# Bias tables of a neighbourhood attention: another order in memory, six pieces instead of eight, two of them loaded earlier

### Which function is being tuned?

```python
mod = silu(c) @ w_ada + b_ada                 # shift1, scale1, gate1, shift2, scale2, gate2
h   = rmsnorm(x, norm1_w) * (1 + scale1) + shift1
q, k, v, u, g_a, g_b = split(h @ w_in + b_in)
q, k = rmsnorm(q per head, q_norm_w), rmsnorm(k per head, k_norm_w)
scores = einsum(q_row, k_window) * scale + rpb[head, row offset, column offset]
y_na = (softmax(scores) @ v_window) @ w_na_out
y_fn = real(fft2(u)) @ w_fn_out + b_fn_out
x = x + gate1 * ((sigmoid(g_a) * y_na + sigmoid(g_b) * y_fn) @ w_o)
h2 = rmsnorm(x, norm2_w) * (1 + scale2) + shift2
x = x + gate2 * (square(relu(h2 @ w_mlp_in)) @ w_mlp_out)
```

### What does the change do?

The tables are ordered by kind first and head second, and loaded in six pieces of 2560 entries (four heads of one kind each). The joint weight tile becomes two tiles, q and k at 14 KB and v and u at 30 KB of the arena, each loaded in eight transfers of 1024 columns, v and u first. Pieces 0 and 1 (kind 0) load once the last product with the weights of q and k is done, while v and Fourier products run; pieces 2 to 5 wait for the last product as before. ScalarE takes the exponentials of pieces 0 and 1 ahead of the attention, and those of pieces 2 to 5 in items 3, 4, 10 and 11. The host's table function writes the new order.

```diff
--- before.py
+++ after.py
@@ -118,7 +118,8 @@
         modblk = V(202 * KB, [128, 512], F32)
         tmpd2 = V(204 * KB, [128, 4, 128], F32)

-        Wqkvu = V(14 * KB, [128, 8, 2048], BF16)
+        Wqk = V(14 * KB, [128, 8, 1024], BF16)
+        Wvu = V(30 * KB, [128, 8, 1024], BF16)
         qT = V(46 * KB, [128, 4, 2048], BF16)
         kT = V(62 * KB, [128, 4, 2304], BF16)
         Vaug = V(80 * KB, [128, 18, 8, 65], BF16)
@@ -137,7 +138,7 @@
         sq = [V(199 * KB + i * KB, [128, 512], BF16) for i in range(3)]
         rstd = [V(202 * KB + i * 2 * KB, [128, 512], F32) for i in range(2)]

-        btab = V(14 * KB, [128, 8, 3, 640], BF16)
+        btab = V(14 * KB, [128, 3, 8, 640], BF16)
         btab_v = btab.rearrange("p a b c -> p (a b c)")
         attT = V(163 * KB, [128, 4, 2048], BF16)
         NSB = 3
@@ -189,9 +190,10 @@
         d_constp = sem("d_constp")
         d_gate = sem("d_gate")
         d_wada = [sem(f"d_wadabuf{i}") for i in range(3)]
-        d_W = sem("d_W")
+        d_Wvu = sem("d_Wvu")
+        d_Wqk = sem("d_Wqk")
         d_x = [sem(f"d_x{i}") for i in range(2)]
-        d_btab = [sem(f"d_btab{i}") for i in range(8)]
+        d_btab = [sem(f"d_btab{i}") for i in range(6)]
         d_wada2 = sem("d_wada2")
         d_gate2 = sem("d_gate2")
         d_bu = sem("d_bu")
@@ -370,7 +372,9 @@
                     b += 1
                 elif kind in ("u", "q", "k", "v", "f"):
                     if p == 0:
-                        e.wait_ge(d_W, 128)
+                        e.wait_ge(d_Wvu, 128)
+                    if p == 1:
+                        e.wait_ge(d_Wqk, 128)
                     if Sx < 9 and Sx not in seen:
                         seen.add(Sx)
                         n_seen += n_tiles(Sx)
@@ -384,21 +388,21 @@
                         ins = e.matmul(ps, lhsT=f1[:, 2 + half, :], rhs=u_oth[:, cg, :], start=False, stop=True)
                     elif kind == "v" and Sx == 9:
                         for kc in range(8):
-                            ins = e.matmul(ps, lhsT=hT_rp[:, kc, :, idx], rhs=Wqkvu[:, kc, 1024:1536],
+                            ins = e.matmul(ps, lhsT=hT_rp[:, kc, :, idx], rhs=Wvu[:, kc, 0:512],
                                            start=(kc == 0), stop=(kc == 7))
                     elif kind == "u":
                         for kc in range(8):
                             ins = e.matmul(ps, lhsT=hts(Sx)[:, kc, idx * 128:(idx + 1) * 128],
-                                           rhs=Wqkvu[:, kc, 1536:2048], start=(kc == 0), stop=(kc == 7))
+                                           rhs=Wvu[:, kc, 512:1024], start=(kc == 0), stop=(kc == 7))
                     elif kind == "v":
                         for kc in range(8):
                             ins = e.matmul(ps, lhsT=hts(Sx)[:, kc, idx * 128:(idx + 1) * 128],
-                                           rhs=Wqkvu[:, kc, 1024:1536], start=(kc == 0), stop=(kc == 7))
+                                           rhs=Wvu[:, kc, 0:512], start=(kc == 0), stop=(kc == 7))
                     else:
                         c0 = {"q": 0, "k": 512}[kind] + idx * 128
                         n = 256 if Sx == 8 else 512
                         for kc in range(8):
-                            ins = e.matmul(ps[:, 0:n], lhsT=Wqkvu[:, kc, c0:c0 + 128], rhs=hts(Sx)[:, kc, 0:n],
+                            ins = e.matmul(ps[:, 0:n], lhsT=Wqk[:, kc, c0:c0 + 128], rhs=hts(Sx)[:, kc, 0:n],
                                            start=(kc == 0), stop=(kc == 7))
                     ins.then_inc(s_proj_mm, 1)
                     p += 1
@@ -640,10 +644,13 @@
                     e.activation(out=r, in_=r, func=AF.Exp, scale=-0.5).then_inc(s_rstd, 1)
                     q2 += 1

-            for i in range(8):
+            def exp_bias(i):
                 e.wait_ge(d_btab[i], 16)
-                e.activation(out=btab_v[:, i * 1920:(i + 1) * 1920], in_=btab_v[:, i * 1920:(i + 1) * 1920],
+                e.activation(out=btab_v[:, i * 2560:(i + 1) * 2560], in_=btab_v[:, i * 2560:(i + 1) * 2560],
                              func=AF.Exp).then_inc(s_ebias, 1)
+
+            exp_bias(0)
+            exp_bias(1)
             e.wait_ge(s_hT, 34)
             e.wait_ge(s_proj_mm, N_PROJ)

@@ -659,6 +666,8 @@
             for it in range(N_IT):
                 if it + 2 < N_IT:
                     exp_scores(it + 2)
+                if it in (3, 4, 10, 11):
+                    exp_bias({3: 2, 4: 3, 10: 4, 11: 5}[it])
                 if it % 14 == 10 and it // 14 < 8:
                     m = it // 14
                     if (4 + m) // 2 not in (2, 5):
@@ -825,12 +834,12 @@

             def weigh(j):
                 lp, h = ITEMS[j]
-                if j < 8:
-                    e.wait_ge(s_ebias, h + 1)
+                if lp < 3:
+                    e.wait_ge(s_ebias, 2 * lp + h // 4 + 1)
                 e.wait_ge(s_exp, j + 1)
                 if j >= NSB:
                     e.wait_ge(s_PV, j - NSB + 1)
-                e.tensor_tensor(out=Pb[j % NSB], in0=tmpS[j % NSB], in1=btab[:, h, min(lp, 2), :],
+                e.tensor_tensor(out=Pb[j % NSB], in0=tmpS[j % NSB], in1=btab[:, min(lp, 2), h, :],
                                 op=ALU.mult).then_inc(s_P, 1)

             def att_bias(lp):
@@ -978,12 +987,16 @@
                     e.wait_ge(s_ada_mm, nb - 2)
                 e.dma_start(out=wada_buf[nb % 3], in_=wada_v[:, :, nb * 512:(nb + 1) * 512]).then_inc(d_wada[nb % 3], 16)
             for kc in range(8):
-                e.dma_start(out=Wqkvu[:, kc, :], in_=win_v[:, kc, 0:2048]).then_inc(d_W, 16)
-
-            e.wait_ge(s_proj_mm, N_PROJ)
-            for i in range(8):
-                e.dma_start(out=btab_v[:, i * 1920:(i + 1) * 1920],
-                            in_=btab_d[:, i * 1920:(i + 1) * 1920]).then_inc(d_btab[i], 16)
+                e.dma_start(out=Wvu[:, kc, :], in_=win_v[:, kc, 1024:2048]).then_inc(d_Wvu, 16)
+            for kc in range(8):
+                e.dma_start(out=Wqk[:, kc, :], in_=win_v[:, kc, 0:1024]).then_inc(d_Wqk, 16)
+
+            e.wait_ge(s_proj_mm, PROJ_END[8])
+            for i in range(6):
+                if i == 2:
+                    e.wait_ge(s_proj_mm, N_PROJ)
+                e.dma_start(out=btab_v[:, i * 2560:(i + 1) * 2560],
+                            in_=btab_d[:, i * 2560:(i + 1) * 2560]).then_inc(d_btab[i], 16)
             e.wait_ge(s_qk, 36)
             e.wait_ge(s_bones, 36)
             for m in range(8):
...
```

More of the change, by code:

```diff
@@ L1150, in _bias_tables @@
     R = _rows(hf)
-    tab = np.full((128, 8, 3, 640), NEG, np.float32)
+    tab = np.full((128, 3, 8, 640), NEG, np.float32)
     qcol = kcol = _cols()
@@ L1170, in _bias_tables @@
                     blk = np.where(colok[None], vals, NEG).astype(np.float32)
-                    tab[a::2, :, kind, jj * 128 + e:jj * 128 + 128:2] = blk.transpose(1, 0, 2)
+                    tab[a::2, kind, :, jj * 128 + e:jj * 128 + 128:2] = blk.transpose(1, 0, 2)
     return np.ascontiguousarray(tab.reshape(128, 8 * 3 * 640))
```

### Where does the old version spend its time?

The page is one execution under the profiler, slowest core; times in us unless marked ns, Lnnn a source line. Parts: engine busy times, 40 slices in busy tenths (PEclk is TensorE's granted clock), DMA queues, the critical chain, the costliest instruction groups (busy, mean ns, idle before and its releaser), DMA issues.

```text
span 1400.3 us, 17166 instructions; the slowest of 8 cores (1391.9 to 1400.3 us)
## 1 busy us (share of the span) xinstructions
PE 1099.4 (79%) x5860; PEld 529.1 (38%) x5860; DVE 648.3 (46%) x792; ACT 444.3 (32%) x723; POOL 179.6 (13%) x150
## 2 busy tenths in 40 slices
PE   1255656575780778787499998969999999999998
PEld 0022322232440545455144443434444444444443
DVE  0257666767560556657122222893333333333333
ACT  0245454545103544444122222652111111211120
POOL 2000000000010000001033333226012211400000
PEclk9577867686995565656799999989999999999999
DMA  9911212120149442435700003747031221200112
GB/s 142 188 64 46 75 45 76 43 78 31 25 109 224 72 59 33 61 44 90 139 30 31 30 1 87 215 150 163 18 60 49 72 35 32 84 1 1 60 61 121
DMA packets 44948, 103.20 MB, mean 74 GB/s; under 512 B 5312, under 2 KB 22080, under 8 KB 44224
## 3 DMA queue, kind: packets, MB, share of 16 engines
q0 software_dynamic: 22176, 36.57, 17.6%
q1 hardware_dynamic: 22688, 65.54, 14.4%
HBM read 125.04 MB, written 12.58 MB: 98 GB/s over the span
## 4 chain that ended last, share of the span: by engine, by line
PE 64%; DMA 10%; issue 10%; DVE 9%; ACT 6%; DVEq 0%; POOL 0%; SPq 0%; ACTq 0%; POOLq 0%
PE ps_all L572 16%; PE ps_all L590 16%; PE ps_all L391 4%; PE ps_all L518 4%; PE ps_all L521 4%; PE ps_all L426 4%; DMA arena<-x 4%; DMA arena<-btab 3%; PE ps_all L450 2%; PE ps_all L401 2%; PE ps_all L387 2%; PE ps_all L527 2%; PE ps_all L524 2%; PE ps_all L463 2%; DVE arena L803 2%
## 5 line engine op out<-in xcount | busy, mean ns | idle before, releaser
L572 PE MATMUL ps_all<-arena 128*128 128x512 bf16 x1024 | 231.7, 380 | 4.0 <-DVE arena L931 2.6
L590 PE MATMUL ps_all<-arena 128*128 128x512 bf16 x1024 | 223.5, 379 | 0.0
L725 ACT ACTIVATE arena<-ps_all 128x512 f32<-128x512 f32 x128 | 76.4, 597 | 352.4 <-PE ps_all L572 351.6
L955 DVE SCALAR_TENSOR_TENSOR arena<-ps_all,arena 128x512 bf16<-128x512 f32 x128 | 88.5, 691 | 145.5 <-ACT arena L725 145.5
L572 PEld LDWEIGHTS ps_all<-arena 128*128 128x128 bf16 x1024 | 94.5, 97 | 138.7 <-issue 41.1
L590 PEld LDWEIGHTS ps_all<-arena 128*128 128x128 bf16 x1024 | 100.2, 98 | 120.8
L968 DVE TENSOR_TENSOR arena<-ps_all,arena 128x1024 f32<-128x1024 f32 x64 | 78.4, 1224 | 140.0 <-PE ps_all L590 140.0
L654 ACT ACTIVATE arena<-ps_all 128x640 bf16<-128x640 f32 x128 | 89.4, 704 | 87.2 <-PE ps_all L426 76.9
L426 PE MATMUL ps_all<-arena 64*128 64x128 bf16 x640 | 82.7, 285 | 43.5 <-ACT arena L654 41.8
L818 DVE SCALAR_TENSOR_TENSOR arena<-arena 128x512 bf16<-128x512 f32 (+1 forms) x36 | 81.0, 2293 | 55.9 <-ACT arena L640 55.9
L833 DVE TENSOR_TENSOR arena<-arena 128x640 bf16<-128x640 bf16 x128 | 63.8, 511 | 91.1 <-ACT arena L654 89.2
(11 more groups left out here) (111 smaller groups left out, 1239.7 us busy)
## 6 DMA issues: line engine op xcount, KB each, us to landing
arena<-x SPq DMA_DIRECT2D x50, 512.0 KB, 3.6
arena<-w SPq DMA_DIRECT2D x32, 512.0 KB, 4.0
arena<-w_ada POOLq DMA_DIRECT2D x12, 1024.0 KB, 10.6
arena<-w_in POOLq DMA_DIRECT2D x16, 512.0 KB, 20.5
arena<-w POOLq DMA_DIRECT2D x32, 256.0 KB, 9.9
out<-arena SPq DMA_DIRECT2D x16, 512.0 KB, 2.7
fscr<-arena SPq DMA_DIRECT2D x64, 64.0 KB, 2.0
arena<-fscr SPq DMA_DIRECT2D x4, 1024.0 KB, 19.9
```

The lines of the kernel that those rows point to most:

```text
L572: ins = e.matmul(bank(f % 2), lhsT=W1q[qt % 2][:, kc, fc * 128:(fc + 1) * 128], rhs=h2T[:, kc, tb * 512:(tb + 1) * 512], start=(kc == 0), ...
L590: ins = e.matmul(PS[2 + n % 2][:, half * 512:(half + 1) * 512], lhsT=aTq[i % 2][:, fc, tl * 128:(tl + 1) * 128], rhs=W2q[qt % 2][:, fc, ha ...
L955: e.scalar_tensor_tensor(out=aTq[i % 2][:, fc, :], in0=bank(f % 2), scalar=0.0, in1=sqf[f % 2], op0=ALU.is_gt, op1=ALU.mult).then_inc(s_aT, 1)
```

### What were the times without the change?

| what | value |
|---|---|
| time, median of 3 runs | 1405.63 us (1402.45 to 1424.79) |
| the profiled execution's own time, and its span | 1401.82 us, 1400.3 us |
| spans of the 8 cores | 1391.9 to 1400.3 us |
| TensorE matmul busy | 1099.4 us, 79% |
| VectorE busy | 648.3 us, 46% |
| ScalarE busy | 444.3 us, 32% |
| chain that ended last | TensorE 64%, DMA 10% (3% of all: bias tables), issue 10%, VectorE 9%, ScalarE 6% |

### What happened to the run time?

Run time went down by 0.87%.

The changed kernel took 1392.45 us (median of four runs), the kernel before 1404.34 us beside it: a ratio of 0.9913 (95% interval 0.9885 to 0.9941), so about 12 us are won. The forecast was 1387 us.

The account below looks back on a forecast made before the run. TensorE's 41.20 us wait for bias pieces goes, but the first adaLN block, landing near 449 us, limits the gain: its products start about 20 us earlier. The sum, 1405.6 less about 19, gave 1387 us, range 1373 to 1398.

Parts of the forecast that it names:

- The early start: Handover from input projections to attention: with pieces 0 and 1 loaded early, attention can start at about 416 us, not 457.38.
- what two pieces less are worth in the queue: GpSimd's queue ahead of the first adaLN block: two of six new pieces gone, about 16 us, block lands near 449 us.
- the gain if the scratch transfers took part of the freed bandwidth: At the first adaLN block's products: Fourier scratch transfers share the engines, so products start 12 us earlier instead of 20.
- the sum: Whole kernel: everything behind the attention shifts with the block's products, so the time is 1405.6 less about 19 us.
- The opening: Weight loads at the kernel's start: the same bytes in twice as many transfers, claimed neutral.
- the strongest way to no gain: Kernel's start: sixteen smaller weight transfers delay first x tiles and products by some 20 us, giving 1408 us.
- The exponentials inside the loop: Attention's item loop: the other four bias exponentials, 2.4 us each, fall where ScalarE has slack.

### Why was the prediction right in kind and too large in size?

**The main cause.** The change wins 12 us of 1404 because the first adaLN block of the attention's eleventh item lands earlier, not because the attention starts earlier. GpSimd's queue loads that block behind the bias pieces that are issued after the last product; the change takes two of the six pieces (1280 of 3840 KB as written) out of that stretch. Means over the cores: the attention's first product with v moves by 38.8 us (457.9 to 419.1 us), the block's products by 13.5 us (469.7 to 456.2 us), the span by 12.4 us. From the block's products to the end it takes between 925 and 928 us in the kernel before, the changed one and four variants of them, so what the block gains is what the kernel gains.

**The early start was right and was not the gain.** The prediction said that attention starts near 416 us, runs ten items and then waits. It does: TensorE waits 18.86 us for the block on the slowest core. With pieces 0 and 1 loaded late again, in the new order and with the exponentials inside the item loop, the attention still started 25.6 us earlier than before the change, but the kernel took 1402.0 us: the block waited behind six pieces and its products started at 466.3 us. With the block loaded ahead of pieces 2 to 5 instead, the wait vanished and the kernel took 1373.3 us. These two runs change only when GpSimd's queue issues its loads, and in which order, and the changed kernel's time lies between theirs.

**The step that failed in size: what two pieces less are worth in the queue.** The prediction priced them at 16 us, the time that the last 2.67 old pieces had taken; it named 12 us as the gain if the scratch transfers took part of the freed bandwidth, and gave that less weight. Two kernels that differ in this alone measure the term: with pieces 0 and 1 loaded late again the block's products start at 466.3 us and the kernel takes 1402.0 us, in the changed kernel 456.2 us and 1392.5 us. So two pieces less are worth about 10 us, not 16. Against the kernel before, the last product stands 1.4 us later, and a little less is left: the block is issued at 419.2 us and lands 45.2 us later before the change (means of the cores), at 418.6 us and 37.5 us later after it: it lands 8.4 us earlier, not 16. The other 5 us of the 13.5 are the slack by which TensorE used to come later than the block (464.4 us landed, 469.7 us used), which the sum did contain. The 16 us had been read in a stretch in which four scratch loads of 1 MB ran beside the pieces. Ahead of those loads the trace of the kernel before has a lower price (slowest core; line 645 takes the exponential of a piece once it is there, 1081 loads the scratch):

```profile
420.22 1.80 ACT L645 ACTIVATE arena<-arena 128x1920 bf16<-128x1920 bf16 x1 [46.31 <-DMA arena<-btab]
424.68 1.80 ACT L645 ACTIVATE arena<-arena 128x1920 bf16<-128x1920 bf16 x1 [2.65 <-DMA arena<-btab]
427.65 2.43 SPq L1081 DMA_DIRECT2D arena<-fscr  x4
428.54 1.80 ACT L645 ACTIVATE arena<-arena 128x1920 bf16<-128x1920 bf16 x1 [2.06 <-DMA arena<-btab]
```

Two old pieces took 8.3 us there, so an estimate for 2.67 is 11 us. In the changed kernel the exponentials of pieces 2 and 3 start 5.2 us apart (426.16 and 431.34 us), which makes 10.4 us for two. Taking pieces away doesn't take the scratch loads away: they then run beside pieces 4 and 5 and the block itself, and on the slowest core of either kernel the last of them has landed before the block (by 456.5 of 464.7 us before, by 458.3 of 458.5 us after). So their cost stays, and what goes is the price of two pieces without them. This reading is argued from the rows; no run has all six pieces ahead of the block and the scratch loads held back. On the slowest core of the changed kernel they are issued at 437.83 us (windows of that core: window, length, busy time and instructions of PE, PEld, DVE, ACT and POOL, granted clock, DMA share, GB/s):

```profile
432.00:438.00 6.00, 2.36 (x23) 1.75 (x24) 2.65 (x8) 4.27 (x5) 0.00 (x0) 0.50 1.03 175
438.00:459.00 21.00, 2.14 (x21) 1.37 (x19) 1.24 (x3) 3.63 (x3) 0.00 (x0) 0.50 1.01 275
```

The DMA share is 1 on both sides of 438 us, but the bytes moved rise from 175 to 275 GB/s when the scratch loads come in: here a share of 1 doesn't say that no more bytes can be moved. That the scratch loads come in at the block's cost all the same is shown by holding them back until the blocks' products, together with the 0.5 MB behind them, with nothing changed in GpSimd's queue: the block landed after 26.0 us on that kernel's slowest core, instead of 38.6 us, and the kernel took 1380.4 us, 12 us less than the changed one. The Trainium skill, in DMA: Bandwidth & Descriptors, section Rules for kernel authors, says that spreading transfers over issuing engines gains no bandwidth because all run on the same 16 DMA engines and interleave; that run agrees as to the sharing, and the rise in GB/s between loads of two kinds (the pieces are converted on the way, the scratch isn't) neither confirms nor refutes the rest.

**The opening was right to be left out, nearly.** Sixteen weight transfers instead of eight were called neutral, and a loss of some 20 us there was the strongest way to no gain. The weights in halves alone took 1405.3 us beside 1405.4 us of the kernel before (ratio 0.9994 to 1.0015). Up to 2 us could hide in that interval; in the traces the last product stands 1.4 us later, a delay that the 13.5 us at the block already contain, and one execution each doesn't show that it comes from the opening.

**The exponentials inside the loop** were said to fall into ScalarE's slack, and the trace of the changed kernel shows no cost at the end: those of pieces 2 and 3 made ScalarE wait 2.04 and 2.26 us for their data, all before the longer wait of the eleventh item.

### What carries over to other kernels?

When a wait goes, look in the same queue for what stood behind it and by how little it used to come in time: a wait of 41 us hid a block that landed only 5 us before it was needed, and that block set the gain. Price bytes that leave a queue by how long such bytes take where no other queue's loads run beside them (10 to 11 us by such rows here, and 10 us as measured), not by how long the last ones took beside loads that stay (16 us). And order a queue by when its data are needed: putting the block first was worth another 19 us, more than the change itself.

### What was not expected of the hardware?

How much one queue's loads slow another's: with the 4 MB of SyncE's scratch loads beside it and 0.5 MB behind them the block of GpSimd's queue took 38.6 us from issue to landing, and 26.0 us without, with the same four pieces ahead of it (slowest core of either kernel; 37.5 and 25.4 us in the mean of the cores). The scratch loads gained as well: a median of 15.3 us to landing for each when issued together beside the pieces (first row, changed kernel), 6.9 us when spread over four blocks (second row, the run that held them back; both are the landing line of the scratch loads). How much of that the pieces cost, and how much the four loads cost one another when issued together, isn't separated.

```profile
DMA to landing us min/median/max: 10.1/15.3/19.0
```

```profile
DMA to landing us min/median/max: 6.3/6.9/7.8
```
